# Group 1's norms in one block, weight stores at other dates, row statistics later, and the turns of normed rows issued by ScalarE

## The chip, the cores and the metric

The kernel runs on all 8 NeuronCores of one Trainium2 chip, one sequence of the prompt and 16 sequences of the decode batch on each. The cores exchange nothing; all run the same program on their own data and share the weights in HBM. The metric is the device time of the slowest core in microseconds (us). Three runs of the kernel before gave 1652.29, 1653.28 and 1669.46 us, a median of 1653.28.

## The reference, cut to what matters

One hybrid decoder layer on `x` (4096 tokens of 1024 columns on each core) and on 128 decode tokens:

```python
n = rmsnorm(h, ln_mix)
zq, zf, zi, zg, sq, sk, sv = split(n @ w_in)      # HGRN2 q, f, i, gate | attention q, k, v
o_hg  = hgrn2(zq, zf, zi, zg, state)              # chunked recurrence, per-head norm, gate
o_swa = sliding_window_attention(sq, sk, sv, sinks)   # window 128, one sink logit per head
h = h + concat(o_hg, o_swa) @ w_out
h = h + square(relu(rmsnorm(h, ln_mlp) @ w_up)) @ w_down
y = rmsnorm(h, ln_final)
```

`w_up` is 1024 x 4096 and `w_down` 4096 x 1024. All products run in bf16 with float32 sums. Outputs are `y`, the recurrent states and the key and value windows, for the prompt and for the decode tokens.

## The kernel before, in words

**Tiles and groups.** The 32 tiles of 128 tokens form 8 groups of 4 tiles. Group 8 is the decode batch (one tile). A group is worked on in three steps that belong to different periods: its input projection, its attention and recurrence, and its MLP.

**The plan.** `full_plan` makes one list of steps, each with a date, and sorts it. All five engine programs walk this one list and emit what is theirs of each step, so the dates set the order on every engine and nothing else does; waits on semaphores are put in where data or a buffer is needed. `prologue` holds groups 0 and 1 up to the first MLP; `period(p)` holds the MLP of group p (4 quarters of 8 `up` and 8 `dn` steps), the attention of group p+1, the norms and the input projection of group p+2. A position in a period is one product of 8 matmuls with 512 columns. In a period, positions 0 to 55 are quarters 0 to 2 and the last quarter's `up`; 56 to 63 are the output projection `out` of group p+1, 64 to 71 the last `dn`, and from 72 on comes the input projection (`zf`, `zq`, `zg`, `sq`, `sk`, then `zi` with `sv`).

**Norms and turns.** A norm has three steps: row statistics (`n1a`, `n2a`: square and sum, Ln, Exp on ScalarE, L847 to L853), the scaling (`n1s`, `n2s`: VectorE, L1112, into one of two buffers `xnb`), and the turn of the normed rows so that columns lie on partitions. In the prologue the turn is made by TensorE and copied by VectorE or ScalarE (`n1b`, `n2b`, L609, L1156). In the periods it is a DMA transpose (`n1t`, `n2t`, L1668), which SyncE issues on its queue. VectorE may not write an `xnb` buffer before the turn two rows earlier has landed.

**Weights.** 24 chunks of 1 MB (bf16) are used in each period through a ring of 6 buffers `s_wr`. A chunk comes either from `wall`, the float32 weights, with a cast, issued by GpSimd (L1554), or from `wbf`, the bf16 copy that the kernel itself has stored in HBM, issued by SyncE (L1641). `STORE_AT` says in which period a chunk of `w_up` (8 to 15) or `w_down` (16 to 23) is stored (L1651, SyncE); until then each of its loads is a cast. The store is issued after the chunk's first use of that period, and the next load into its buffer waits for it.

**Rows of x.** `xstage` loads group p+2's tiles for the statistics early in period p, into buffers that the stored `y` of group p-1 leaves. When a tile is scaled, `xload` (L1621, SyncE too) brings the tile of group p+1 into the same buffer as the residual, which the `out` step of that tile adds to (VectorE, L1120).

So SyncE's queue holds, in order: loads of x, loads and stores of weights, stores of `y` and the turns; a wait of one holds up all behind it. ScalarE evicts the `up` results (L997, L1003), the gates and the attention weights (L956), in the plan's order. PSUM has 3 banks for the dense products; TensorE (PE) stops when the bank three products back isn't evicted.

## Time and profile before

| | |
|---|---|
| median of 3 runs | 1653.28 us |
| the profiled execution, slowest core | 1650.83 us |
| its span (first to last instruction, core 0) | 1649.8 us |
| spans of the 8 cores | 1622.9 to 1649.8 us |
| PE busy | 1506.1 us (91%) |
| ScalarE, VectorE busy | 815.7 us (49%), 850.4 us (52%) |
| queue of casts (GpSimd) | 50.86 MB, 19.9% of 16 DMA engines' time |
| queue of all other DMAs | 242.69 MB, 47.4% |

The span is the time from the first to the last instruction of a core. A matmul row counts PE as busy also while it runs at a lower clock, so the granted clock stands beside it where it matters. The chain of waits is followed back from the last instruction. A DMA's time to landing runs from its issue to its semaphore.

### The profile page before, as it was taken

The numbers are of one execution on the slowest core, as the hardware profiler recorded it, in microseconds if no ns is written. First come the engines' busy times: TensorE is split into PE (matmuls) and PEld (weight loads), VectorE is DVE, ScalarE is ACT, GpSimd is POOL, SyncE is SP. The second block draws the span as 40 slices with busy tenths as digits, with TensorE's granted clock in tenths as the row PEclk, the third lists the DMA queues.
The fourth block names the chain that finished last, engine by engine and source line by source line (L and its number), as shares of the span: only waits on it lengthen the run. The fifth ranks groups of instructions, "written<-read, shape, count | busy, mean of one in ns | idle before, by whom it ended". The sixth has DMA issues, their size and how long they took to land.

```text
span 1649.8 us, 28215 instructions; the slowest of 8 cores (1622.9 to 1649.8 us)
## 1 busy us (share of the span) xinstructions
PE 1506.1 (91%) x8427; PEld 711.8 (43%) x8427; DVE 850.4 (52%) x1774; ACT 815.7 (49%) x1871; POOL 64.2 (4%) x115
## 2 busy tenths in 40 slices
PE   5677899999699999879999999999999988999997
PEld 2333344444244444334444444444444543445453
DVE  2547356536364475334755375537564385665223
ACT  4565664544454565415655356536554454453234
POOL 2000000000000000000000000000000021200000
PEclk9788999999799999989999999999999998999999
DMA  8914899749996489994887667554756368547321
GB/s 182 218 59 103 161 212 216 180 151 157 233 207 187 152 229 109 200 227 164 249 214 184 232 206 240 167 166 165 247 174 168 123 148 274 179 143 233 130 104 64
DMA packets 131791, 295.33 MB, mean 179 GB/s; under 512 B 67616, under 2 KB 93216, under 8 KB 105760
## 3 DMA queue, kind: packets, MB, share of 16 engines
q1 hardware_dynamic: 119680, 242.69, 47.4%
q0 software_dynamic: 11968, 50.86, 19.9%
q8 instruction: 75, 1.23, 0.3%
q14 instruction: 68, 0.56, 0.2%
HBM read 283.52 MB, written 48.63 MB: 201 GB/s over the span
## 4 chain that ended last, share of the span: by engine, by line
PE 72%; DMA 9%; ACT 6%; DVE 5%; issue 4%; SPq 3%; ACTq 0%; DVEq 0%; POOL 0%; POOLq 0%
PE pb L581 33%; PE pb L717 22%; PE pb L588 10%; DMA s_xres<-x 3%; DMA wbf<-s_wr 2%; SPq L1668 2%; ACT s_rl L997 1%; PE pb L597 1%; DMA s_hnT<-s_xnb 1%; ACT s_junk L847 1%; ACT s_Pr L956 1%; PE pb L698 1%; PE pb L650 1%; DVE s_xres L1170 1%; PE pb L834 1%
## 5 line engine op out<-in xcount | busy, mean ns | idle before, releaser
L581 PE MATMUL pb<-s_hnT,s_wr 128*128 128x512 bf16 x2048 | 469.7, 383 | 24.5 <-DVE s_xres L1120 19.3
L717 PE MATMUL pb<-s_wr,s_aT 128*128 128x512 bf16 x2048 | 470.8, 382 | 21.7 <-ACT s_aT L1003 12.1
L1120 DVE TENSOR_TENSOR s_xres<-pb,s_xres 128x512 f32<-128x512 f32 x320 | 218.5, 689 | 306.4 <-PE pb L717 207.1
L717 PEld LDWEIGHTS pb<-s_wr,s_aT 128*128 128x128 bf16 x2048 | 195.3, 98 | 263.8 <-issue 52.8
L581 PEld LDWEIGHTS pb<-s_hnT,s_wr 128*128 128x128 bf16 x2048 | 195.9, 99 | 256.9 <-issue 42.1
L997 ACT ACTIVATE s_rl<-pb 128x512 bf16<-128x512 f32 x256 | 152.4, 595 | 165.1 <-PE pb L581 162.6
L581 PE MATMUL pb<-s_XN,s_wr 128*128 128x512 bf16 x952 | 210.5, 382 | 5.4 <-DMA s_wr<-wall 4.7
L1003 ACT ACTIVATE s_aT<-s_rl 128x512 bf16<-128x512 bf16 x256 | 161.2, 630 | 26.4 <-ACT s_rl L997 1.5
L581 PEld LDWEIGHTS pb<-s_XN,s_wr 128*128 128x128 bf16 x952 | 93.4, 98 | 118.9 <-issue 9.9
L847 ACT ACTIVATE s_junk<-s_xres 128x1024 bf16<-128x1024 f32 x69 | 72.8, 1055 | 141.9 <-DVE s_xres L1120 81.8
L588 PE MATMUL pb<-s_wr,s_omT 128*128 128x512 bf16 x512 | 116.9, 389 | 7.7 <-DMA s_wr<-wbf 7.0
L956 ACT ACTIVATE s_Pr<-pb,s_mneg 128x128 bf16<-128x128 f32 x256 | 90.0, 363 | 61.7 <-DVE s_mneg L1261 61.7
L859 ACT ACTIVATE s_U<-pb 128x512 bf16<-128x512 f32 (+1 forms) x100 | 59.1, 596 | 78.3 <-PE pb L581 58.1
L1188 DVE CAST s_U<-pb 128x512 bf16<-128x512 f32 x32 | 21.9, 688 | 137.2 <-PE pb L581 136.5
L1112 DVE SCALAR_TENSOR_TENSOR s_xnb<-s_xres,s_rs,s_lnmix 128x1024 bf16<-128x1024 f32 x33 | 42.3, 1281 | 88.5 <-ACT s_rs L853 79.0
L588 PEld LDWEIGHTS pb<-s_wr,s_omT 128*128 128x128 bf16 x512 | 50.6, 100 | 70.9 <-issue 14.4
L859 ACT ACT_TABLE_LOAD x15 | 19.2, 1283 | 102.1 <-PE pb L581 102.1
L588 PE MATMUL pb<-s_wr,s_XN 128*128 128x512 bf16 (+2 forms) x448 | 63.4, 300 | 0.0
L1243 DVE COPY_PREDICATED pb<-s_before,pb 128x256 f32<-128x256 uint16 x124 | 46.8, 423 | 27.4 <-PE pb L650 27.4
L1554 POOL DMA_DIRECT2D s_wr<-wall x47 | 25.1, 535 | 842.0 <-PE pb L717 391.9
L1112 DVE SCALAR_TENSOR_TENSOR s_xnb<-s_xres,s_rs,s_lnmlp 128x1024 bf16<-128x1024 f32 x32 | 40.9, 1278 | 27.7 <-DMA s_hnT<-s_xnb 22.9
L1255 DVE TENSOR_REDUCE s_mx<-pb 128x2 f32<-128x256 f32 x128 | 48.4, 420 | 6.9 <-DVE pb L1243 0.5
(216 smaller groups left out, 1372.8 us busy)
## 6 DMA issues: line engine op xcount, KB each, us to landing
s_wr<-wbf SPq DMA_DIRECT2D x132, 1024.0 KB, 5.5
s_wr<-wall POOLq DMA_DIRECT2D x47, 1024.0 KB, 15.9
s_xres<-x SPq DMA_DIRECT2D x60, 512.0 KB, 8.9
wbf<-s_wr SPq DMA_DIRECT2D x23, 1024.0 KB, 11.3
y<-s_xres SPq DMA_DIRECT2D x32, 512.0 KB, 5.2
s_SGR<-st SPq DMA_DIRECT2D x16, 256.0 KB, 4.8
ss<-s_SGR SPq DMA_DIRECT2D x16, 256.0 KB, 3.9
s_wr<-wbf SPq DMA_DIRECT2D x6, 512.0 KB, 4.8
```

Of the source, the lines that this page charges most:

```text
L581: m = pe.matmul(PB[b][:, :], lhsT=W[:, k, col:col + 128], rhs=rhs[:, k, :], start=(k == 0), stop=(k == 7))
L588: m = pe.matmul(PB[b][:, 0:c1 - c0], lhsT=lhs[:, k, j * 128:(j + 1) * 128], rhs=W[:, k, c0:c1], start=(k == 0), stop=(k == 7))
L717: m = pe.matmul(PB[b][:, :], lhsT=aT[:, f, j * 128:(j + 1) * 128], rhs=W[:, f, :], start=(f == 0), stop=(f == 7))
L847: act.activation(out=junk[:, :], in_=xs_[:, :], func=AF.Square, accum_out=ssq[i][:, 0:1]).then_inc(s("ssq"), 1)
L859: act.activation(out=dst, in_=PB[b][:, cols], func=func, scale=scale).then_inc(s("free%d" % b), 1)
L956: m = act.activation(out=Pr[j % 2][:, hd, :], in_=PB[b][:, gg * 256 + 128:(gg + 1) * 256], func=AF.Exp, scale=0.125, bias=mneg[:, hd:hd + ...
L997: act.activation(out=r[:, :], in_=PB[b][:, :], func=AF.Relu).then_inc(s("free%d" % b), 1)
L1003: act.activation(out=aT[:, i, :], in_=r[:, :], func=AF.Square).then_inc(s("aT"), 1)
L1112: dve.scalar_tensor_tensor(out=xnb[r % NXB][:, :], in0=xs_[:, :], scalar=rs[norm_no[key] % NSTAT][:, 0:1], in1=ln[:, :], op0=ALU.mult, op1 ...
L1120: dve.tensor_tensor(out=h, in0=PB[b][:, :], in1=h, op=ALU.add).then_inc(s("free%d" % b), 1)
L1243: m = dve.copy_predicated(out=sc[:, :, 128:256], mask=before[:, :].bitcast(U16).unsqueeze(1).broadcast_to([128, 2, 128]), data=sc[:, :, 0: ...
L1255: m = dve.tensor_reduce(out=mx[:, hd:hd + 2], in_=PB[b].rearrange("p (g c) -> p g c", g=2)[:, :, 128:256], op=ALU.max, axis=mybir.AxisList ...
```

## The change

It edits tables of dates and moves one block of code.

- **Prologue.** Group 1's statistics, scalings and turns, which lay between the gate steps of group 0 and ahead of `zf` of group 1, stand in one block right behind `zq` of group 0, with group 0's `sq` products between the turns. All later steps of the prologue get other dates; its planned length goes from 129.0 to 121.0.
- **Stores.** `STORE_AT` has other periods: 6 chunks are stored in period 0 (14, 15, 19, 23, 18, 22), 6 in period 1 (8, 9, 16, 20, 12, 13), 2 in period 2 (10, 11), 2 in period 3 (17, 21). Before it was 4 in each (8, 9, 16, 20; 10, 11, 17, 21; 12, 13, 18, 22; 14, 15, 19, 23). Cast loads go from 48 to 40.
- **Row statistics.** In periods 0 to 4 `n1a` of tile j goes from position 13.5 + 11 j to 22.0 + 11 j, and `n1s`, `n1t` and `xload` of the tile with it. In period 5 it stays at 13.5.
- **Turns.** `n1t` and `n2t` (54 DMA transposes) are issued by ScalarE on its own queue instead of by SyncE, with the same waits. They stand 2.4 behind `n1a` (1.5 before) and 5.2 behind `out` (4.4 before).

```diff
-STORE_AT = {cid: (cid - 8) // 2 if cid < 16 else (cid - 16) % 4 for cid in range(8, NCH)}
+STORE_AT = {14: 0, 15: 0, 19: 0, 23: 0, 18: 0, 22: 0, 8: 1, 9: 1, 16: 1, 20: 1, 12: 1, 13: 1, 10: 2, 11: 2, 17: 3, 21: 3}
@@ prologue
     for j in range(G):
-        o = at + 11.0 + 2.2 * j
-        ev += [(o, ("n1a", 1, j)), (o + 1.6, ("n1s", 1, j)), (o + 3.1 if j < G - 1 else at + 22.0, ("n1b", 1, j))]
+        o = at + 16.5 + 1.9 * j
+        ev += [(o, ("n1a", 1, j)), (o + 1.6, ("n1s", 1, j)), (o + 4.5, ("n1b", 1, j))]
+    steps("sq", 0, (19.5, 21.5, 23.5, 25.5))
...
-    return ev, at + 129.0
+    return ev, at + 121.0
@@ period
-                       (pos + 3.6, ("n2s", p + 1, j)), (pos + 4.4, ("n2t", p + 1, j))]
+                       (pos + 3.6, ("n2s", p + 1, j)), (pos + 5.2, ("n2t", p + 1, j))]
...
-            o = at + 13.5 + 11.0 * j
+            o = at + (13.5 if p + 2 == NG - 1 else 22.0) + 11.0 * j
             ev += [(at + 8.2 + 0.8 * j, ("xstage", p + 2, j)), (o, ("n1a", p + 2, j)), (o + 1.4, ("n1s", p + 2, j)),
-                   (o + 1.5, ("n1t", p + 2, j)), (o + (10.0 if p + 2 == NG - 1 and j == 0 else 2.5), ("xload", p + 1, j))]
+                   (o + 2.4, ("n1t", p + 2, j)), (o + (10.0 if p + 2 == NG - 1 and j == 0 else 2.6), ("xload", p + 1, j))]
@@ act_program (the same block is taken out of sp_program)
+            elif k in ("n1t", "n2t"):
...
+                act.wait_ge(*on(("row", r)))
+                act.dma_start(out=dst, in_=xnb[r % NXB][:, :], transpose=True).then_inc(s("tr%d" % (r % NXB)), 16)
```

**Place 1**, PE from the program's start. L609 (L610 in the change) are the turns of normed rows, 8 matmuls to a tile, the first 32 being group 0's; `s_XN` holds group 0's turned rows, `s_aT` group 1's. Before:

```order
L609 MATMUL pb<-s_ident,s_xnb 128x128 x32
L581 MATMUL pb<-s_XN,s_wr 128x512 x64
L609 MATMUL pb<-s_ident,s_xnb 128x128 x32
L581 MATMUL pb<-s_aT,s_wr 128x512 x32
L581 MATMUL pb<-s_XN,s_wr 128x512 x40
```

The change:

```order
L610 MATMUL pb<-s_ident,s_xnb 128x128 x32
L582 MATMUL pb<-s_XN,s_wr 128x512 x72
L610 MATMUL pb<-s_ident,s_xnb 128x128 x8
L582 MATMUL pb<-s_XN,s_wr 128x512 x8
L610 MATMUL pb<-s_ident,s_xnb 128x128 x8
L582 MATMUL pb<-s_XN,s_wr 128x512 x8
L610 MATMUL pb<-s_ident,s_xnb 128x128 x8
L582 MATMUL pb<-s_XN,s_wr 128x512 x8
L610 MATMUL pb<-s_ident,s_xnb 128x128 x8
L582 MATMUL pb<-s_XN,s_wr 128x512 x8
```

The four `sq` products of group 0 (32 of the matmuls on `s_XN`) now lie before and between group 1's four turns, and `zf` of group 1 (on `s_aT`), which followed the turns, is not among these rows any more.

**Place 2**, SyncE's queue in period 2, from the stores of `y` to the third tile's `xload`. Before:

```order
L1718 DMA y<-s_xres 128x1024 x2
L1621 DMA s_xres<-x 128x1024 x4
L1668 DMA_TRANSPOSE s_XN<-s_xnb 128x8x128
L1621 DMA s_xres<-x 128x1024
L1668 DMA_TRANSPOSE s_XN<-s_xnb 128x8x128
L1621 DMA s_xres<-x 128x1024
L1651 DMA wbf<-s_wr 128x4096
L1641 DMA s_wr<-wbf 128x4096
L1651 DMA wbf<-s_wr 128x4096
L1668 DMA_TRANSPOSE s_XN<-s_xnb 128x8x128
L1621 DMA s_xres<-x 128x1024
```

The change:

```order
L1719 DMA y<-s_xres 128x1024 x4
L1637 DMA s_xres<-x 128x1024 x4
L1657 DMA s_wr<-wbf 128x4096 x4
L1667 DMA wbf<-s_wr 128x4096
L1637 DMA s_xres<-x 128x1024
L1657 DMA s_wr<-wbf 128x4096
L1667 DMA wbf<-s_wr 128x4096
L1657 DMA s_wr<-wbf 128x4096
L1620 DMA ks<-ck 16x15360
L1657 DMA s_wr<-wbf 128x4096
L1637 DMA s_xres<-x 128x1024
```

The transposes are gone from the queue, and the first store stands ahead of the first tile's `xload` instead of behind two transposes.

**Place 3**, ScalarE in period 3 around the third tile's turn. L1013 and L1019 evict an `up` product, L848 to L854 are the statistics, L972 the attention weights of two halves, L985 the square for the head norm. The change:

```order
L848 ACTIVATE s_junk,s_ssq<-s_xres 128x1024
L851 ACTIVATE s_tv<-s_ssq,s_epsc 128x1
L854 ACTIVATE s_rs<-s_tv 128x1
L972 ACTIVATE s_Pr,s_den<-pb,s_mneg 128x128 x4
L891 DMA_TRANSPOSE s_XN<-s_xnb 128x8x128
L972 ACTIVATE s_Pr,s_den<-pb,s_mneg 128x128 x4
L977 ACTIVATE s_es<-s_dsk 128x8
L1013 ACTIVATE s_rl<-pb 128x512
L1019 ACTIVATE s_aT<-s_rl 128x512
L985 ACTIVATE s_sqn<-pb 128x512
```

The transpose now stands between the two halves of a tile's attention weights, with the next `up` eviction behind it.

## Rows read from the trace of the kernel before

**Rows 1.** Spans and clocks of two cores.

```profile
core 0: 1649.8 us, clock 0.967
core 3: 1628.0 us, clock 0.973
```

**Rows 2.** Chain of waits, core 0: start us, us, what; the periods' first products, other landmarks.

```profile
193.08 6.85 PE pb L581 x24
...
373.30 5.18 PE pb L581 x24
...
572.12 5.18 PE pb L581 x24
...
777.28 5.18 PE pb L581 x24
...
889.25 13.81 PE pb L588 x64
...
916.88 29.35 PE pb L581 x136
...
955.00 5.18 PE pb L581 x24
```

**Rows 3.** Timeline of PE, the start: start us, us, instruction, idle before and releaser.

```profile
23.38 16.69 PE L581 MATMUL pb<-s_XN,s_wr 128*128 128x512 bf16 x64 [4.71 <-DMA s_wr<-wall]
...
59.20 1.01 PE L581 MATMUL pb<-s_aT,s_wr 128*128 128x512 bf16 x2 [2.46 <-DVE s_aT L1156]
```

**Rows 4.** The cast load issued at 34.60 (POOL), and its time to landing.

```profile
34.60 0.53 POOL L1554 DMA_DIRECT2D s_wr<-wall  x1 [21.13 <-DMA s_xres<-x]
...
DMA to landing us min/median/max: 11.2/11.2/11.2
```

**Rows 5.** Page, DMA queues: packets, MB, share of 16 engines.

```profile
q1 hardware_dynamic: 119680, 242.69, 47.4%
q0 software_dynamic: 11968, 50.86, 19.9%
```

**Rows 6.** Period 1's stall: ScalarE's and PE's timeline, and the chain.

```profile
424.91 1.06 ACT L847 ACTIVATE s_junk<-s_xres 128x1024 bf16<-128x1024 f32 x1 [27.88 <-DMA s_xres<-x]
...
428.88 3.26 PE L581 MATMUL pb<-s_hnT,s_wr 128*128 128x512 bf16 x8 [19.29 <-DVE s_xres L1120]
...
394.38 30.34 DMA s_xres<-x
```

**Rows 7.** Period 2: SyncE's transpose in the chain, and GpSimd's next cast load.

```profile
628.42 27.78 SPq L1668
...
701.03 0.53 POOL L1554 DMA_DIRECT2D s_wr<-wall  x1 [63.78 <-DMA wbf<-s_wr]
```

**Rows 8.** The same period on core 3: first products of periods 2 and 3.

```profile
570.65 5.18 PE pb L581 x24
...
754.83 5.18 PE pb L581 x24
```

**Rows 9.** Line L1668: duration of an issue in ns (min/median/max); landing of all 54.

```profile
L1668 SPq DMA_TRANSPOSE s_XN<-s_xnb x24: 1237/1858/27783, 227.2 to 1235.9; - x24
...
DMA to landing us min/median/max: 3.0/6.7/49.7
```

**Rows 10.** Period 3, ScalarE and VectorE around a tile's statistics, then its `xload` on SyncE.

```profile
871.46 0.20 ACT L853 ACTIVATE s_rs<-s_tv 128x1 f32<-128x1 f32 x1
...
875.35 1.28 DVE L1112 SCALAR_TENSOR_TENSOR s_xnb<-s_xres,s_rs,s_lnmix 128x1024 bf16<-128x1024 f32 x1
...
901.52 0.68 DVE L1120 TENSOR_TENSOR s_xres<-pb,s_xres 128x512 f32<-128x512 f32 x1
...
878.47 0.53 SPq L1621 DMA_DIRECT2D s_xres<-x  x1
```

**Rows 11.** Landing of that `xload`, and of one in period 0 (issued at 253.55).

```profile
DMA to landing us min/median/max: 8.2/8.2/8.2
...
DMA to landing us min/median/max: 23.6/23.6/23.6
```

More of the change, by code:

```diff
@@ L86, in prologue @@
     for j in range(G):
[L87 to L100 removed]
+        o = at + 16.5 + 1.9 * j
+        ev += [(o, ("n1a", 1, j)), (o + 1.6, ("n1s", 1, j)), (o + 4.5, ("n1b", 1, j))]
+    steps("sq", 0, (19.5, 21.5, 23.5, 25.5))
+    ev += gate_items(0, at + 24.5, 3.4, (0.0, 0.9, 2.2, 4.0))
+    steps("sk", 0, (28.0,))
+    steps("zi", 0, (31.5, 33.7, 35.9, 45.2))
+    steps("zf", 1, row(38.3, 4))
+    steps("zg", 0, row(50.9, 4))
+    steps("zq", 1, row(57.8, 4))
+    steps("sq", 1, (47.4, 49.1, 69.5, 72.0))
+    steps("sk", 1, (74.0,))
+    steps("zi", 1, (83.0, 86.0, 97.5, 100.0))
+    for j, b in enumerate((41.0, 61.5, 78.5, 95.5)):
+        late = {"ho": 58.6, "pv": 59.4} if j == 0 else {}
         ev += [(at + late.get(t[0], o), t) for o, t in att_items(0, j, b, ATT0)]
[L102 removed]
+    for j, o in enumerate((78.0, 90.5, 103.0, 110.0)):
         o += at
[L104 to L108 removed]
+        ev += [(o, ("out", 0, j, 0)), (o + 1.9, ("out", 0, j, 1)), (o + 4.5, ("n2a", 0, j)), (o + 6.4, ("n2s", 0, j)),
+               (o + 9.6, ("n2b", 0, j))]
+    for h, o in enumerate((99.5, 105.0, 110.5, 115.0)):
+        ev += [(at + o + d, (k, 1, h)) for k, d in (("ga", 0.0), ("gs", 0.9), ("ge", 2.4), ("gm", 4.2))]
+    steps("zg", 1, (107.0, 114.0, 116.0, 118.0))
+    return ev, at + 121.0
 def period(p, at):
@@ L144, in period @@
         for j in range(G):
[L145 removed]
+            o = at + (13.5 if p + 2 == NG - 1 else 22.0) + 11.0 * j
             ev += [(at + 8.2 + 0.8 * j, ("xstage", p + 2, j)), (o, ("n1a", p + 2, j)), (o + 1.4, ("n1s", p + 2, j)),
[L147 removed]
+                   (o + 2.4, ("n1t", p + 2, j)), (o + (10.0 if p + 2 == NG - 1 and j == 0 else 2.6), ("xload", p + 1, j))]
         if p + 2 == NG - 1:
             ev += [(at + 15.5, ("xstage", SG, 0)), (at + 19.6, ("n1a", SG, 0)), (at + 21.0, ("n1s", SG, 0)),
[L150 removed]
+                   (at + 22.0, ("n1t", SG, 0))]
         for kind, n in (("zf", 4), ("zq", 4), ("zg", 4), ("sq", 4), ("sk", 1), ("zi", 4)):
@@ L876, in act_program @@
                 C.put(("turned", "n2", g, j), "free%d" % b, n)
+            elif k in ("n1t", "n2t"):
+                g, j = t[1:]
+                key = (k[:2], g, j)
+                r = row_no[key]
+                if g == SG:
+                    dst = xnTS if k == "n1t" else hnTS
+                else:
+                    dst = (xnT if k == "n1t" else hnT)[:, 0:8, j * 128:(j + 1) * 128]
+                if k == "n1t" and g != SG:
+                    act.wait_ge(*full((("sv", g - 1, 3) if g > 2 else ("zg", 0, 3), "o")))
+                elif g != SG:
+                    act.wait_ge(*full((("up", g - 1, 3, 7), "o")))
+                act.wait_ge(*on(("row", r)))
+                act.dma_start(out=dst, in_=xnb[r % NXB][:, :], transpose=True).then_inc(s("tr%d" % (r % NXB)), 16)
+                C.at(("turned", k[:2], g, j), "tr%d" % (r % NXB), 16)
             elif k == "n1a":
@@ L1654, in sp_program @@
                 finals.append(("wst", u))
-            elif k in ("n1t", "n2t"):
-                g, j = t[1:]
-                key = (k[:2], g, j)
-                r = row_no[key]
-                if g == SG:
-                    dst = xnTS if k == "n1t" else hnTS
-                else:
-                    dst = (xnT if k == "n1t" else hnT)[:, 0:8, j * 128:(j + 1) * 128]
-                if k == "n1t" and g != SG:
-                    sp.wait_ge(*full((("sv", g - 1, 3) if g > 2 else ("zg", 0, 3), "o")))
-                elif g != SG:
-                    sp.wait_ge(*full((("up", g - 1, 3, 7), "o")))
-                sp.wait_ge(*on(("row", r)))
-                sp.dma_start(out=dst, in_=xnb[r % NXB][:, :], transpose=True).then_inc(s("tr%d" % (r % NXB)), 16)
-                C.at(("turned", k[:2], g, j), "tr%d" % (r % NXB), 16)
             elif k == "sv":
```

20 lines of the change are left out of this document (1 added, 19 removed).

## The prediction

> **What bounds the kernel now.** I read the spans first: core 0 sets the time with 1649.8 us, core 3 needs 1628.0 with the same program [rows 1]. Then the chain of waits, for the dates at which each period's first product starts [rows 2]. Period 3 lasts 955.00 - 777.28 = 177.7 us, and PE is in the chain nearly all of it: that is what a period costs when nothing is late. The prologue ends at 193.08. Period 1 lasts 198.8 and period 2 205.2, so 21.1 and 27.5 us are lost there; core 3's period 2 lasts 754.83 - 570.65 = 184.2 [rows 8]. So the dense products bound the kernel, and what an edit can win is in the prologue and in periods 1 and 2. What is lost where:
>
> Prologue: the first 64 products end at 23.38 + 16.69 = 40.1, and the next dense one starts at 59.20 [rows 3]. In these 19.1 us PE only turns group 1's four tiles.
>
> Period 1: ScalarE sits 27.88 us at the statistics of group 3's first tile until its x lands, 30.3 us after the issue, and PE stops for 19.29 [rows 6].
>
> Period 2: SyncE needs 27.78 us to issue one transpose at 628.42. The weight stores are queued behind it, and GpSimd's next cast waits 63.78 us for a store to free its buffer [rows 7]. On core 3, which loses 6.5 us there, things go nearly to plan.
>
> **The change part by part.** The sum is made against the profiled execution (1650.83 us); the median of the runs is 2.45 us above it.
>
> *Prologue.* Group 0's `sq` products now stand between the turns. They need the third weight chunk, which is issued at 34.60 and lands 11.2 us later, at 45.8 [rows 4]; its issue hangs on x, which the change leaves alone. From there 4 `sq` products and 4 turns follow: a product of 8 takes 29.35 / 17 = 1.73 us [rows 2], and a turn, 8 matmuls of 128 columns, no more than that: between 7 and 14 us, to about 57 with 11. Before, PE stood at 59.20 with these four products still to do: 2 + 4 x 1.73 = 9 us ahead, and the statistics in one piece on ScalarE save some more changes of tables. The rest of the prologue is a chain of attention tiles that the new dates start earlier by as much. I take -10. Ends: 0, if the attention chain of the last tile sets the end whatever stands before it, and -19, the whole gap.
>
> *Row statistics later.* Positions 0 to 55 take 889.25 - 777.28 = 112 us, 2.0 us each [rows 2], so 8.5 positions are 17 us. At equal landing of x, ScalarE's wait of 27.88 would shrink to 11 and PE's stop of 19.29 to about 2. But the DMA work in front of it grows, next point.
>
> *Stores and casts.* A cast costs 19.9% of 1649.8 us over 47.5 MB-loads, 6.9 us of all 16 engines; a MB on the other queue at most 47.4% over 242.69 MB, 3.2 us [rows 5]. Eight casts fewer free 8 x (6.9 - 3.2) = 30 us, which counts only where DMA is behind. By period: period 0 has the same 16 casts with 6 stores instead of 4, but now in its second half; it ran at its length with 4 in front, so 0. Period 2 has 4 casts and 2 stores instead of 8 and 4: 21 us less. Period 1 has 10 casts and 6 stores instead of 12 and 4, and they come early: by the time x is asked for, 4 of the loads that were copies are casts (15 us) and up to 3 stores (10 us) are in the queues. If x lands 9 us later for it, PE's stop in period 1 is 2 + 9 = 11 instead of 19: -8. Ends: -17, and 19.3 + 25 - 17 = 27, which is +8.
>
> *Turns off SyncE.* The 27.78 us issue no longer holds up stores; with that and the 21 us less of DMA work, period 2 should look like period 3, which carries 4 casts with 4 stores at full pace. I leave it 4 us of loss out of 27.5: -23. Ends: -27, and 0.
>
> *Turns on ScalarE.* Each issue takes 1.24 us at least [rows 9], 54 times, 67 us of an engine that is busy for half of the span; and ScalarE now waits for the scaled row. In the row of period 3 the statistics end at 871.7 and VectorE scales from 875.35 to 876.6 [rows 10]: ScalarE would stand there for 5 us, then issue. 28 of the turns (and one of the decode tile) lie in `out` and the last `dn`, where ScalarE has only statistics: 0. Of a group's four `n1t`, three fall into `dn` or `out` stretches as well and one into `up`, where three PSUM banks forgive about 3.5 us. I take 1 us for a period, 6 in all: +6. Ends: 0, and 24 x (5 + 1.2 - 3.5) = +65 if none is hidden. What waits behind such a turn is the second half of the attention weights and the next `up` eviction, and PE for both.
>
> *x as residual, later.* The fourth tile's `xload` is issued at 878.47 and lands 8.2 us later; its `out` sum comes at 901.52 [rows 10, 11]. Its statistics move from position 46.5 to 55, behind the last `up`, so 15 us: issue 893.5, landing 901.7. It just arrives. Period 0 is the exception, where a landing took 23.6 us [rows 11]. +3 for the five periods; ends 0 and 5 x 4 = +20.
>
> Sum: -10 - 8 - 23 + 6 + 3 = -32; 1650.83 - 32 = 1618.8, and with the 2.45 to the median **1621 us**.
>
> The page "DMA: Bandwidth & Descriptors" of the Trainium skill, section "Issuing engines are not separate DMA queues", says that DMAs of all issuers share the same 16 engines, and that another issuer saves only the time to issue. By that rule the long landing of period 2's turns would stay when ScalarE issues them; that is the rival of the stall that stays, below.
>
> **The rivals.**
>
> *Blocked ScalarE (slower).* The long issue is not SyncE's affair but comes from the DMA load: one issue took 27.78 us where the median is 1.86 [rows 9]. On ScalarE it stops the evictions, and after 3.5 us PE: 24.3 us each. Place: the first `n1t` of periods 0, 1 and 2. Three such: -32 + 73 = +41, 1694 us. Against it: the issue was long only with y, x and other turns ahead of it in SyncE's queue, and ScalarE's holds nothing but turns. From two such issues on the time is about that of before (-32 + 49), from three slower. The skill's page just named says, in "Queues, rings and completion order", that SP and ACT each have their own ring on the same engines but no descriptor generator of their own; no row here shows either, and the chance of this rival goes by the issue times alone.
>
> *Period 1 gets worse.* Casts and stores in front make x land later than the 17 us cover: +8 instead of -8, 1637 us. For it: the landing of 30.3 us came with fewer casts in front.
>
> *The stall of period 2 stays.* The slow turns themselves (landing up to 49.7 us [rows 9]) hold the two `xnb` buffers, whoever issues them: 1644 us. Core 3 without the long landing and core 0 with it run the same queue, so the landing may be the cause and the queue only its victim. Against: the lighter DMA load.
>
> *The prologue gains nothing*, since the last attention tile sets its end: 1631 us.
>
> *Late residuals*: 4 us in each of five periods: 1638 us.
>
> **How the numbers follow.** Forecast 0.40; blocked ScalarE 0.12; period 1 worse 0.17; period 2 stays 0.12; prologue 0.11; late residuals 0.08. One per cent is 16.5 us and about what a measurement can tell: faster is below 1637, slower above 1670. Faster: 0.40 + 0.11 + 0.08 of period 1 + 0.02 of period 2 + 0.03 of the residuals = 0.64. Slower: blocked ScalarE, 0.12. Within: the rest, 0.24. Range 1604 to 1654: downward from 1621 by the ends of prologue and period 1 (-9 and -9 more), upward to the stall that stays with 10 us of ScalarE's cost on top; outside are blocked ScalarE and a few hundredths below.
>
> **What would show it.** First product of period 0 near 183 instead of 193.08; period 1 near 190 long with ScalarE's wait for x about 20 us; period 2 below 184, with no wait of GpSimd above 30 us for a store; periods 3 and 4 at 178 to 180, the excess being ScalarE's turns; every issue of a turn on ScalarE below 4 us. A turn of over 10 us on ScalarE with a PE gap behind it would prove the slower rival, a landing above 40 us with short issues the stall that stays.

## The result and the profile after

The changed kernel takes 1717.73 us (median of 4 runs; before, beside it: 1656.42). The ratio is 1.0325, with a 95% interval of 1.0218 to 1.0432: 3.3% slower where 2% faster was forecast, and above the range. One of the four runs (1848.88 us) was in a slower state that shows in single executions of most kernels here, before and after, so the ratio is of the other three (1702.08 to 1722.48 us). The profiled execution's slowest core is core 5 with a span of 1711.9 us; the others need 1661.9 to 1699.5. The page's lines on it, with the DMA queues (q10 is ScalarE's):

```profile
span 1711.9 us, 28219 instructions; the slowest of 8 cores (1661.9 to 1711.9 us)
...
PE 1523.1 (89%) x8427; PEld 713.5 (42%) x8427; DVE 851.1 (50%) x1774; ACT 812.3 (47%) x1867; POOL 59.6 (3%) x107
...
q1 hardware_dynamic: 63808, 236.91, 43.0%
q0 software_dynamic: 10816, 42.47, 15.5%
q10 hardware_dynamic: 57024, 14.16, 8.2%
```

The casts fell from 50.86 to 42.47 MB [rows 5]. The transposes are 14.16 MB in 57,024 packets, nearly half of all packets for a twentieth of the bytes.

First products of the periods give their lengths. Before is core 0 of its profile, [rows 2] carried on to period 6; after is core 5, and core 6 beside it. A mean is over the eight cores of the profile:

| period | start of 0 | 0 | 1 | 2 | 3 | 4 | 5 |
|---|---|---|---|---|---|---|---|
| before, core 0 | 193.1 | 180.1 | 198.8 | 205.2 | 177.7 | 177.7 | 192.2 |
| before, mean | 191.1 | 180.3 | 197.6 | 197.5 | 177.7 | 177.8 | 191.3 |
| after, core 5 | 185.3 | 206.9 | 195.3 | 190.5 | 194.9 | 194.9 | 204.6 |
| after, core 6 | 188.4 | 193.5 | 194.2 | 180.4 | 192.5 | 187.9 | 202.3 |
| after, mean | 187.3 | 202.4 | 192.4 | 189.0 | 190.5 | 189.1 | 202.8 |

From core 0 before to core 5 after the prologue gives 8 us and period 2 gives 15; in the mean of the cores it is 4 and 9. The loss is in periods 0, 3, 4 and 5, which were not behind before. Periods 3 and 4, at their full pace before, are 17 us longer each on core 5, 13 and 11 in the mean.

**Period 3, core 5.** ScalarE's timeline in the `out` stretch; L848 to L854 are the statistics, L891 a turn's issue:

```profile
905.05 1.23 ACTq L891 DMA_TRANSPOSE s_hnT<-s_xnb  x1
...
908.50 1.23 ACTq L891 DMA_TRANSPOSE s_hnT<-s_xnb  x1
...
911.83 0.20 ACT L854 ACTIVATE s_rs<-s_tv 128x1 f32<-128x1 f32 x1
912.23 15.57 ACTq L891 DMA_TRANSPOSE s_hnT<-s_xnb  x2
```

SyncE's timeline in the same stretch, then VectorE's and PE's:

```profile
907.60 2.05 SPq L1657 DMA_DIRECT2D s_wr<-wbf  x2
916.23 0.56 SPq L1654 DMA_DIRECT2D s_wr<-wbf  x1
```

```profile
925.20 1.29 DVE L1128 SCALAR_TENSOR_TENSOR s_xnb<-s_xres,s_rs,s_lnmlp 128x1024 bf16<-128x1024 f32 x1 [11.69 <-DMA s_hnT<-s_xnb]
```

```profile
927.24 7.75 PE L718 MATMUL pb<-s_wr,s_aT 128*128 128x512 bf16 x24 [9.41 <-DVE s_xres L1136]
```

The landing of the turn issued at 908.50, by its line in the trace (L891, that one instruction):

```profile
DMA to landing us min/median/max: 16.5/16.5/16.5
```

The issues take 1.23 us (the 15.57 are two issues with the wait for the row between them). ScalarE is not held up by issuing. The first turn lands in 3.1 us; the second flies with two weight copies of 1 MB that SyncE issues at 907.60, and needs 16.5 us. VectorE may not write its `xnb` buffer before, waits 11.69 us, and its sums behind that keep the PSUM banks full: PE stops for 9.41. Before, on core 0, the first three turns landed in 3.1, 6.7 and 9.8 us beside the same copies and at nearly the same dates, in one queue: SyncE issued a copy at 901.48, the second turn at 901.96 and the next copy at 903.45. It is so on all cores: in periods 3 to 5 the second and third `n2` turn of a group land in 14.1 us in the median of 48 (6.1 to 20.1), against 6.8 (5.9 to 11.4) before. The stop costs more than its length, since the clock goes with it. Windows of 25 us of the change (columns: PE, PEld, DVE, ACT and POOL busy, granted clock in full speeds, DMA share, GB/s):

```profile
885.00:910.00 25.00, 25.00 (x124) 11.38 (x123) 11.40 (x16) 15.59 (x32) 0.00 (x0) 1.00 0.52 160
910.00:935.00 25.00, 15.59 (x62) 6.36 (x60) 6.94 (x9) 1.65 (x4) 0.00 (x0) 0.80 0.92 125
935.00:960.00 25.00, 25.00 (x117) 11.33 (x116) 2.75 (x4) 11.17 (x16) 0.00 (x0) 1.00 0.49 169
```

In the middle one PE runs 62 matmuls instead of some 120, partly at the lower of the clock's two levels (1.2 GHz): a mean of 0.80 against 1.00 (2.4 GHz) on either side. The DMA engines are busy to 0.92 there and move less than in the calm windows. The sum over core 5 (waiting instruction, whom it waited for: us, times, longest):

```profile
DVE s_xnb L1128 <- DMA s_hnT<-s_xnb: 71.5, 6, 14.8
...
PE pb L718 <- DVE s_xres L1136: 68.4, 7, 12.9
```

Six of these seven stops lie in the `out` and last `dn` stretches, one in each of the periods 0 to 5. The DMA view of the 20 us around it (bytes in MB, share of 16 engines), first the change from 905 to 925, then before from 898 to 918, the same place:

```profile
DMA packets 3045, 2.81 MB, mean 141 GB/s; under 512 B 2717, under 2 KB 2788, under 8 KB 2788
...
q10 hardware_dynamic: 2685, 0.67, 54.1%
q1 hardware_dynamic: 359, 2.13, 48.3%
```

```profile
DMA packets 5605, 4.78 MB, mean 239 GB/s; under 512 B 4279, under 2 KB 5209, under 8 KB 5209
...
q1 hardware_dynamic: 5604, 4.76, 81.5%
```

A turn is 57024 / 54 = 1056 packets. So in 20 us one queue got four turns (4279 small packets) and some 3.7 MB of other data through, and two queues two and a half turns (2685) and 2.13 MB. A transpose's packet took 0.541 x 16 x 20 us / 2685 = 64 ns in the mean. The shares of the two queues add up to 102.4%, so packets of both are under way on one engine at the same time, and such a time is not the engine's for this packet alone.

**Period 0, core 5.** Here a turn falls beside a cast and a weight store. The turn of group 2's third tile is issued at 285.54, the cast at 287.17, the store at 287.63; they land in 34.7, 32.1 and 32.7 us. VectorE waits 11.00 us for the turn's buffer, and later for a residual row, which SyncE could issue only at 331.49, behind weight loads:

```profile
338.22 1.29 DVE L1136 TENSOR_TENSOR s_xres<-pb,s_xres 128x512 f32<-128x512 f32 x2 [14.14 <-DMA s_xres<-x]
```

PE stops for 8.65 and 10.28 us, and the period is 27 us longer.

### The profile page after: what moved, and what is told of

It is laid out like the page before. It is cut to its first block, busy times and chain, and to the rows that moved or that the text cites. A ratio compares the mean times of both kernels' runs of the same rounds, so it can differ in the third digit from the quotient of the medians.

```text
span 1711.9 us, 28219 instructions; the slowest of 8 cores (1661.9 to 1711.9 us)
## 1 busy us (share of the span) xinstructions
PE 1523.1 (89%) x8427; PEld 713.5 (42%) x8427; DVE 851.1 (50%) x1774; ACT 812.3 (47%) x1867; POOL 59.6 (3%) x107
## 3 DMA queue, kind: packets, MB, share of 16 engines
q0 software_dynamic: 10816, 42.47, 15.5%
q10 hardware_dynamic: 57024, 14.16, 8.2%
q8 instruction: 75, 1.23, 0.3%
## 4 chain that ended last, share of the span: by engine, by line
PE 65%; DMA 14%; ACT 9%; issue 6%; DVE 4%; SPq 1%; ACTq 1%; DVEq 0%; POOL 0%; POOLq 0%
PE pb L582 30%; PE pb L718 20%; PE pb L589 8%; DMA s_hnT<-s_xnb 6%; ACT s_rl L1013 3%; DMA wbf<-s_wr 2%; DMA s_xres<-x 2%; ACT s_Pr L972 2%; ACT s_junk L848 2%; PE pb L598 1%; DMA s_wr<-wall 1%; PE pb L699 1%; PE pb L651 1%; ACT s_aT L1019 1%; PE pb L835 1%
## 5 line engine op out<-in xcount | busy, mean ns | idle before, releaser
L718 PE MATMUL pb<-s_wr,s_aT 128*128 128x512 bf16 x2048 | 487.0, 390 | 92.2 <-DVE s_xres L1136 68.4
L582 PEld LDWEIGHTS pb<-s_hnT,s_wr 128*128 128x128 bf16 x2048 | 195.3, 99 | 242.3 <-issue 28.6
L1013 ACT ACTIVATE s_rl<-pb 128x512 bf16<-128x512 f32 x256 | 152.6, 596 | 174.6 <-PE pb L582 161.3
L1019 ACT ACTIVATE s_aT<-s_rl 128x512 bf16<-128x512 bf16 x256 | 161.7, 632 | 26.4 <-ACT s_rl L1013 1.5
L582 PEld LDWEIGHTS pb<-s_XN,s_wr 128*128 128x128 bf16 x952 | 93.6, 99 | 120.3 <-issue 12.9
L589 PE MATMUL pb<-s_wr,s_omT 128*128 128x512 bf16 x512 | 119.9, 396 | 13.5 <-DVE s_xres L1136 8.6
L972 ACT ACTIVATE s_Pr<-pb,s_mneg 128x128 bf16<-128x128 f32 x256 | 90.6, 367 | 75.5 <-DVE s_mneg L1277 52.4
L848 ACT ACTIVATE s_junk<-s_xres 128x1024 bf16<-128x1024 f32 x69 | 72.7, 1054 | 96.6 <-DVE s_xres L1136 71.3
L1002 ACT CAST s_omT<-pb 128x512 bf16<-128x512 f32 x32 | 18.6, 582 | 92.0 <-PE pb L699 92.0
L972 ACT ACTIVATION_READ_ACCUMULATOR s_Pr<-pb,s_mneg 128x1 f32 x256 | 52.9, 207 | 0.0
## 6 DMA issues: line engine op xcount, KB each, us to landing
s_wr<-wbf SPq DMA_DIRECT2D x6, 512.0 KB, 12.4
```

The costliest lines, as they stand in the source:

```text
L582: m = pe.matmul(PB[b][:, :], lhsT=W[:, k, col:col + 128], rhs=rhs[:, k, :], start=(k == 0), stop=(k == 7))
L589: m = pe.matmul(PB[b][:, 0:c1 - c0], lhsT=lhs[:, k, j * 128:(j + 1) * 128], rhs=W[:, k, c0:c1], start=(k == 0), stop=(k == 7))
L718: m = pe.matmul(PB[b][:, :], lhsT=aT[:, f, j * 128:(j + 1) * 128], rhs=W[:, f, :], start=(f == 0), stop=(f == 7))
L848: act.activation(out=junk[:, :], in_=xs_[:, :], func=AF.Square, accum_out=ssq[i][:, 0:1]).then_inc(s("ssq"), 1)
L972: m = act.activation(out=Pr[j % 2][:, hd, :], in_=PB[b][:, gg * 256 + 128:(gg + 1) * 256], func=AF.Exp, scale=0.125, bias=mneg[:, hd:hd + ...
L1013: act.activation(out=r[:, :], in_=PB[b][:, :], func=AF.Relu).then_inc(s("free%d" % b), 1)
```

## The experiments

**Theory A**: a turn on a queue of its own flies beside the copies and casts of other queues instead of in line with them, and lands late; the rest follows by the `xnb` buffers, VectorE and PE. **Its rivals**: later statistics, with the residual rows and turns they push into the next stretch, or the new dates of the stores, cost the time whoever issues the turns; or ScalarE itself is held up. 15 kernels were run. "p3" is the length of period 3; in the expectations e5, e6 and e8 are numbers 6, 7 and 11 here. A mean is over the eight cores of one profile.

### 1. The change with its turns issued by SyncE

```diff
@@ act_program -> sp_program, the whole block of n1t and n2t
-                act.dma_start(out=dst, in_=xnb[r % NXB][:, :], transpose=True)...
+                sp.dma_start(out=dst, in_=xnb[r % NXB][:, :], transpose=True)...
```

> The whole change, but with the 54 turns issued by SyncE again (at the change's dates). Theory A (turns on a queue of their own fly beside the weight copies of SyncE's queue and then land in 15 to 20 us instead of 3 to 8; VectorE waits for their buffer, PE for VectorE): periods 3 and 4 are back at about 178 us, every n2 turn lands within 10 us, and the time is about 1630 us, below the kernel before, since the earlier first product of period 0 (185 instead of 193 us) stays. Theory B (the later row statistics push the last n1 turn against the n2 turns): periods 3 and 4 stay at about 195 us and the time near 1710. Theory C (ScalarE's own waits and issues cost it): also 1630, but then in e2 the landings are short.

Ratio 1.0016 (0.999 to 1.0042), 1652.84 us. On the slowest core (6) the periods are 209.0, 187.0, 181.0, 180.7, 182.3, 196.8. The loss of periods 3 to 5 is gone but for some 3 to 5 us each. That of period 0 is not: 187.3 to 209.0 us over the cores, 195.3 in the mean, against 180.3 before and 202.4 in the change; so the 1630 us of the expectation were missed. The issuer is worth 1.0325 / 1.0016 = 1.031, some 51 us, spread over all periods (5 to 10 us in the mean of each), and something else lengthens period 0 as well.

### 2. The kernel before with its turns issued by ScalarE

```diff
-                       (pos + 3.6, ("n2s", p + 1, j)), (pos + 4.4, ("n2t", p + 1, j))]
+                       (pos + 3.6, ("n2s", p + 1, j)), (pos + 5.2, ("n2t", p + 1, j))]
@@ sp_program -> act_program: the block of n1t and n2t
```

> The kernel before with one part of the change alone: the turns issued by ScalarE, at the change's offsets (n1t 2.4 behind n1a, n2t 5.2 behind out). Theory A: the second and third n2 turn of each group land in 15 to 20 us, each period is about 17 us longer (195 instead of 178), and the time is 1656 + 5 x 17, about 1730 us, less what periods 1 and 2 win. Theory B: about 1660, landings as before. Theory C: about 1730 too, but with landings below 10 us and ScalarE late instead.

Ratio 1.0818 (1.0732 to 1.0903), 1793.4 us: alone this part costs 8%. Core 2's periods are 197.8, 242.1, 205.2, 207.9, 187.0. Line L890, its turns from 300 to 1000 us (count | issue in ns, min/median/max), then their landings:

```profile
L890 ACTq DMA_TRANSPOSE s_hnT<-s_xnb x16: 1247/1368/8388, 326.3 to 999.8; - x16
L890 ACTq DMA_TRANSPOSE s_XN<-s_xnb x13: 1249/1918/16452, 304.3 to 938.9; - x13
DMA to landing us min/median/max: 3.0/13.9/60.9
```

Over all its 54 turns the median landing is 10.7 us, against 6.7 before [rows 9], and one takes 60.9. The second and third `n2` turn of periods 3 to 5 land in 13.1 us in the median of the eight cores (4.0 to 20.2). In period 3 the turns at 894.18, 916.81 and 938.85, which fly beside its casts, land in 31.9, 54.4 and 43.4 us. Most is lost in period 1, which has 12 casts: 234.5 us in the mean against 197.6 before.

In this kernel ScalarE is held up too: a single issue reaches 16.5 us here and 28.1 on core 4. ScalarE's timeline of core 2 in period 0, then PE's:

```profile
274.01 8.06 ACTq L890 DMA_TRANSPOSE s_XN<-s_xnb  x1
282.23 0.60 ACT L1012 ACTIVATE s_rl<-pb 128x512 bf16<-128x512 f32 x1 [7.71 <-issue]
```

```profile
283.69 0.59 PE L717 MATMUL pb<-s_wr,s_aT 128*128 128x512 bf16 x1 [7.69 <-ACT s_aT L1018]
```

PE's stops of over 2 us in periods 0 to 5 add up, in the mean of the cores, to about 39 us for ScalarE and 57 for VectorE's sums. In the change they are under 1 us for ScalarE and 51 for the sums. So theory C, ScalarE itself held up, is a real cost with the old stores, and next to none in the change.

### 3, 4 and 5. One part alone: prologue, statistics, stores

```diff
@@ 3: prologue of the change only    @@ 5: STORE_AT of the change only    @@ 4, statistics only:
-            o = at + 13.5 + 11.0 * j
+            o = at + (13.5 if p + 2 == NG - 1 else 22.0) + 11.0 * j
```

> The kernel before with the change's prologue alone. All theories: the first product of period 0 at about 185 instead of 193 us, periods as before, about 1648 us. If the earlier start shifts the weight loads against other transfers, period 0 to 2 may differ by 10 us either way.

> The kernel before with the later row statistics alone (n1a at position 22 + 11 j in periods 0 to 4, turns by SyncE). Theory A: period 1's stop at x shrinks from 19 us to a few us, periods 3 and 4 stay at 178 to 180, time 1635 to 1650. Theory B: periods 3 and 4 at 195, time about 1700 or more.

> The kernel before with the change's STORE_AT alone. Period 2, with 4 casts and 2 stores instead of 8 and 4, falls from 205 to about 185 us; period 1 gets its casts early and x later: 198 becomes up to 215. Time 1640 to 1650; if period 1 takes back all that period 2 gives, 1655.

| alone | ratio | periods 0 to 3 |
|---|---|---|
| prologue, core 7 | 0.9976 (0.9953 to 1.0) | 180.0, 194.8, 211.8, 177.8 |
| statistics, core 3 | 0.9962 (0.993 to 0.9994) | 181.2, 201.5, 189.9, 184.7 |
| stores, seven of 8 cores | 0.9908 (0.9865 to 0.9952) | 180 to 183, 191 to 194, 179 to 187, 178 to 179 |

The new prologue starts period 0 at 187.2 us in the mean instead of 191.1, 4 us earlier; period 2's stall remains and takes them back (203.7 against 197.5 in the mean). The late statistics alone leave period 0 at 181 on six cores, but it is 188.0 on core 2 and 204.0 on core 6, where a turn lands in 48.5 us and PE stops 16.8 us for a weight copy. They also make period 3 longer, 182 to 187 us on all cores, where 178 to 180 was expected. The stores are the largest gain of the three, most of it in period 2 (182.9 in the mean). On the eighth core of that run (0) period 0 is 204.1: its turns beside the casts land in 30.9, 35.0, 17.8 and 36.4 us, where core 1 of the same run has 9.2, 10.8, 3.5 and 12.5. So even with SyncE as issuer a turn among casts can go either way.

### 6 to 9. The change, turns kept on ScalarE: what must not fly beside them

Four ways to take the three weight copies of the `out` stretch off the turns, each an edit of the change:

```diff
@@ 6: SyncE stands still at each n2t's place until it has landed (the first two copies still fly)
+            elif k == "n2t" and t[1] < NG:
+                sp.wait_ge(*on(("turned", "n2") + t[1:]))
@@ 7: ScalarE issues the copies of chunks 0 and 2;   @@ 8: of chunks 1 and 3
+                act.dma_start(out=WR[slot][:, :], in_=wbf_d[cid]).then_inc(s("wa%d" % slot), 16)
@@ 9: all three copies go behind the fourth turn's landing
+            if inside and t[0] == "wload" and winfo[t[1]][3] == "copy":
+                held.append(t)
...
+            if k == "n2t" and t[1] < NG and t[2] == 3:
+                sp.wait_ge(*on(("turned", "n2") + t[1:]))
```

> The whole change, turns on ScalarE; but at each n2 turn's place SyncE waits until that turn has landed before it issues what is behind it, so the two or three weight copies of the out stretch no longer fly beside the turns. Theory A (copies of another queue slow the turns): n2 turns land in 3 to 8 us, PE's stop of about 10 us in the out stretch of periods 3 and 4 is gone, these periods fall from 195 to about 180 us, and the time from 1718 to about 1660, unless the copies that come later are missed by PE (then a wait for s_wr<-wbf of some us takes its place). Theory C (ScalarE's queue as such is slow with two turns in it): landings stay at 15 to 20 us, periods at 195.

> The whole change, turns on ScalarE, but ScalarE issues also the copies of chunks 2 and 0 (the two that SyncE issues ahead of the n2 turns, 1 MB each), so they lie in the same queue as the turns, at the same date. Theory A: the turns queue behind or between them in order and land in 3 to 10 us, periods 3 and 4 fall to about 180 us, time about 1660. If it is the mere load on the 16 DMA engines (theory D), not the second queue, that slows the turns, landings stay at 15 to 20 us and periods at 195.

> The whole change, turns on ScalarE, and the copies of chunks 1 and 3, which fly beside the second and third n2 turn, issued by ScalarE too (e6 had moved chunks 2 and 0, which are issued earlier). Theory A: the same bytes at the same date but in one queue; the n2 turns land in 3 to 10 us as they did behind copies in SyncE's queue before, periods 3 and 4 at 180 to 185, time 1665 to 1680. Theory D (the load of the DMA engines, whatever the queue): landings 15 to 20 us and periods at 190 to 195, time as the change's.

> The whole change, turns on ScalarE; the three weight copies that SyncE issued between the first and the fourth n2 turn of each group (chunks 1, 3, 5; e5 held none of the first two) are issued only when the fourth turn has landed. Theory A (two queues with packets at the same time): all n2 turns land in 3 to 5 us, ScalarE's third and fourth issue no longer waits, PE's stop in the out stretch vanishes and periods 3 and 4 are 178 to 182 us; time 1660 to 1670. Theory C (ScalarE's queue as such): landings stay above 10 us and periods at 190 to 195.

The landings are those of the second and third `n2` turn: in period 3 of the core named, and of the 48 in periods 3 to 5 of all cores.

| | ratio | in p3 | median (range) of 48 | p3, p4 | their means |
|---|---|---|---|---|---|
| before, core 0 | | 6.7, 9.8 | 6.8 (5.9 to 11.4) | 177.7, 177.7 | 177.7, 177.8 |
| the change, core 5 | 1.0325 | 16.5, 15.2 | 14.1 (6.1 to 20.1) | 194.9, 194.9 | 190.5, 189.1 |
| 1, turns by SyncE, core 6 | 1.0016 | 7.5, 6.4 | 7.6 (5.6 to 9.6) | 180.7, 182.3 | 180.9, 182.7 |
| 6, copies still beside the first turns, core 7 | 1.0315 (1.0233 to 1.0398) | 13.8, 10.9 | 11.6 (7.1 to 17.4) | 190.2, 191.8 | 188.4, 188.4 |
| 7, chunks 0 and 2 by ScalarE, core 1 | 1.0302 (1.0252 to 1.0353) | 18.1, 16.6 | 13.6 (6.3 to 18.1) | 194.1, 187.7 | 189.2, 187.4 |
| 8, chunks 1 and 3 by ScalarE, core 1 | 1.0126 (1.0084 to 1.0169) | 6.6, 4.3 | 6.5 (3.3 to 9.4) | 182.1, 184.2 | 183.1, 184.1 |
| 9, no copy beside them, core 2 | 0.9954 (0.9921 to 0.9987) | 3.0, 3.7 | 3.1 (3.0 to 5.0) | 182.8, 179.6 | 181.0, 179.8 |

Numbers 6 and 7 missed their aim. In 6 the wait is over when the first turn has landed: SyncE then issues its two copies (921.46 us on core 7), and the second turn, issued at 921.67, flies with them, so its ratio says nothing for or against A. In 7 I chose the wrong chunks: those of 0 and 2 are issued before the turns anyway (877.94 and 885.39 on core 1), while 1 and 3 (897.01) fly with the second (897.59). Number 8 is that edit on the right chunks: copies and turns in one queue, whose issuer is ScalarE. In the same 20 us of its period 3 (895 to 915 on core 1) 4288 small packets and 4.03 MB in all go through, at 202 GB/s, where the change had 2717 and 2.81 MB at 141. Periods 3 and 4 fall by 13 and 11 us (7 and 5 in the mean); its ratio stays above 1 for a period 0 of 221.6 us on that core, 207.3 in the mean (experiment 13 is on that). In 9 nothing flies beside the turns, and they land in 3 us; no core has a PE stop of over 3 us in the `out` stretches of periods 1 to 5. PE's timeline of 9, core 2, at the place where the change stops:

```profile
889.81 10.31 PE L718 MATMUL pb<-s_wr,s_aT 128*128 128x512 bf16 x47
899.95 5.34 PE L582 MATMUL pb<-s_XN,s_wr 128*128 128x512 bf16 x24
```

There is no idle time in brackets, and the granted clock of that core from 865 to 940 us is 1.00. Together 1, 8 and 9 show A for these stretches from three sides: other issuer, same queue, nothing beside. Number 8 also refutes theory D, as its load is the same at nearly the same dates and only the queue differs. They clear the issuing itself as well: ScalarE issues all turns in 9, whose ratio is just below 1. What the DMA engines do with the packets of two queues to make them slow is not shown.

### 10. The other direction: the kernel before, copies of chunks 0 to 3 by GpSimd

```diff
+                elif cid < 4:
...
+                    pool.dma_start(out=WR[slot][:, :], in_=wbf_d[cid]).then_inc(s("wp%d" % slot), 16)
```

> The kernel before, turns on SyncE, but the copies of chunks 0 to 3 are issued by GpSimd, which has nothing else to do in periods 3 to 5. Theory A: now these copies fly on another queue than the turns, so the second and third n2 turn land in 15 to 20 us instead of 7 to 10, and periods 3 and 4 get 10 to 17 us longer (190 to 195). Theory C (ScalarE's issue is at fault): landings as before, periods at 178.

One run, 1669.16 us. The second and third `n2` turn of periods 3 to 5 land in 10.5 us in the median of the eight cores (8.7 to 14.8), against 6.8 before, though ScalarE issues none of them. Periods 3 and 4 are 180.6 and 186.8 us on core 1, 183.8 and 179.4 on core 0, 182.0 and 181.0 in the mean, against 177.7. The sign is A's; the landings and the periods fall short of the forecast (15 to 20 us, 190 to 195 us), and a time of one run says no more.

### 11 and 12. Mending the change: other dates with the turns on SyncE

```diff
@@ 11: experiment 1, late statistics in period 1 only
+            o = at + (22.0 if p == 1 else 13.5) + 11.0 * j
@@ 12: besides, 8 stores in period 0, 4 in period 1, 4 in period 2
```

> The change with the turns on SyncE, and the later row statistics in period 1 only. All theories: period 0's new stops at x in its out stretch (17 to 29 us in e1) vanish or shrink to under 8 us since its residual loads go back to the earlier date; period 1 keeps about 190, period 2 to 4 about 178 to 184; time about 1653 - 20 - 8 = 1625 us. If period 0's stops come from the six stores in its second half, they stay and the time is about 1645.

> As e8 (turns on SyncE, later statistics in period 1 only), with stores at other dates: chunks 12 to 15, 18, 19, 22, 23 in period 0, chunks 8, 9, 16, 20 in period 1, chunks 10, 11, 17, 21 in period 2. Period 1 has 8 casts and 4 stores instead of 10 and 6, so the wait of 17 to 18 us for a cast (s_wr<-wall) that e8 shows in period 1 of the slow cores should go: period 1 about 185 on all cores, time about 1630. If the two more stores in period 0 disturb the residual rows of x there, period 0 takes it back and the time stays at 1645.

Ratios 0.9956 (0.9928 to 0.9984) and 0.996 (0.9936 to 0.9983): no better than the stores alone. Number 11 did what it was for: period 0 is 183.8 to 187.2 us, 185.4 in the mean, where experiment 1, with later statistics in period 0 too, has 195.3. So with the new stores the later statistics cost 10 us there. But it brought a late cast in period 1 on core 7 (PE stops 18.2 us at 468 for a chunk from `wall`), and number 12, with 8 stores in period 0, a period 0 of 209.6 there and 209.1 on core 4. Both keep the change's new dates of the turns (0.8 to 0.9 later), and periods 3 and 4 of 180 to 182 us on the core named, as experiment 1, where the stores alone have 178 to 179.

### 13. What lengthens period 0

Experiment 9 once more, with period 0's statistics at their old dates:

```diff
+            o = at + (13.5 if p + 2 == NG - 1 or p == 0 else 22.0) + 11.0 * j
```

> The change with the turns on ScalarE's queue, SyncE's three copies behind the fourth n2 turn's landing (as in the run before with that edit: ratio 0.9954, period 0 201.0 us on its slowest core and 186.1 on another), and now the statistics of period 0 at their old dates (13.5 + 11 j). The later dates of periods 1 to 4 stay. If the late statistics and the residual rows behind them are what makes period 0 long, it falls to 181 to 188 us on every core and the time to about 1635 us (ratio 0.985 to 0.99). If it is the turns that lie beside casts (16 casts and 6 stores in period 0, landings of over 30 us), period 0 stays at 190 to 201 us and the ratio at 0.993 to 0.997.

Ratio 0.9992 (0.9961 to 1.0024), 1653.77 us; period 0 is 207.3, 207.3, 203.6, 213.6 and 187.3 us on cores 0, 1, 2, 3 and 7, 200.1 in the mean of all (195.7 in experiment 9). The first outcome is refuted: early statistics don't cure it. The second has the right sign, and the period is longer still than it said. On core 3 the fourth turn (290.79), two casts (291.51, 293.94) and a store (300.77) fly together. The DMA view from 291 to 341:

```profile
DMA packets 2503, 6.04 MB, mean 121 GB/s; under 512 B 1710, under 2 KB 1710, under 8 KB 1921
...
q10 hardware_dynamic: 1608, 0.40, 81.0%
q0 software_dynamic: 278, 2.06, 31.8%
q1 hardware_dynamic: 615, 3.56, 19.6%
...
s_wr<-wall POOLq DMA_DIRECT2D x2, 1024.0 KB, 46.8
```

PE's timeline, where it then waits for a cast:

```profile
335.56 3.57 PE L718 MATMUL pb<-s_wr,s_aT 128*128 128x512 bf16 x8 [18.66 <-DMA s_wr<-wall]
```

The turn lands in 52.0 us, the casts in 43.7 and 50.0. A transpose's packet takes 0.81 x 16 x 50 / 1608 = 403 ns in the mean here, against 64 in the change's stretch above and 0.312 x 16 x 20 / 4224 = 24 in experiment 9's (882 to 902 us, 31.2% for 4224 packets); the three queues' shares add up to 132%, so this too is time shared with others' packets. Turns on ScalarE are thus enough for a long period 0, with the new stores (this run) and with the old ones (experiment 2: 193.5 to 214.5 us, 200.3 in the mean, against 180.3).

Late statistics with the new stores are enough too, with SyncE as issuer (experiment 1 against 11), but on one core only through the same pile: on core 6 of experiment 1 the third turn, a cast and a store issued from 287.3 to 290.3 land in 29.3, 31.8 and 34.2 us. On the other seven no turn of period 0 takes over 20 us. There it is the order in SyncE's queue: on core 0 loads that need their buffers wait 20.5 us for the store issued at 286.92 and 9.8 us for the one issued at 307.93, and the fourth turn, which the later statistics put behind them, is issued at 318.36, though VectorE scaled its rows at 303.48. VectorE waits 13.40 us for that turn's buffer, and PE stops for 11.3.

### 14 and 15. The parts that gain, together

```diff
@@ 14: the kernel before with the change's prologue and STORE_AT.  15: besides,
+            o = at + (18.0 if p == 1 else 13.5) + 11.0 * j
```

> The kernel before with two parts of the change, the new prologue and the new STORE_AT; statistics, turns and their dates as before. The stores alone had ratio 0.9908 (period 0 180 to 183 us on seven cores, 204 on one; period 1 191 to 194; period 2 179 to 187), the prologue alone 0.9976 with the first product of period 0 some 7 us earlier. If the parts add up: first product of period 0 at 184 to 186, periods as with the stores alone, ratio 0.986 to 0.990, about 1635 us. If the earlier start only moves the same DMA work closer together (the loads and casts of period 0 are then asked for 7 us earlier than they can land), period 0 grows by what the prologue gives: ratio 0.991 to 0.995.

> The run beside it (new prologue, new STORE_AT) with one number more: the statistics of period 1 alone at 18.0 + 11 j instead of 13.5 + 11 j, half of the change's shift. Period 1 was 191 to 194 us with the stores alone, since ScalarE waits for x. If x is late there by its landing, 4.5 positions are 9 us and period 1 falls to 183 to 186 us, ratio 0.981 to 0.985. If the later residual rows or the casts (6 stores and 10 casts in that period) set the stop instead, period 1 stays at 190 or more and the ratio is that of the run beside it.

| | median | ratio | period 0 starts | periods 0 to 4 |
|---|---|---|---|---|
| 14, core 0 | 1631.96 us | 0.9853 (0.9821 to 0.9884) | 187.8 | 184.1, 197.3, 186.5, 178.8, 177.7 |
| 15, core 2 | 1628.52 us | 0.9839 (0.9804 to 0.9874) | 184.8 | 181.3, 184.7, 178.5, 177.9, 177.9 |
| 15, core 7 (its slowest) | | | 187.8 | 182.0, 198.5, 187.4, 179.8, 177.7 |

The two parts add up (1 - 0.0024 - 0.0092 = 0.9884 was the sum of them; 0.9853 is at least that), and both kernels beat the one before, by 1.5%, and the change. In 15 ScalarE's wait for x in period 1 falls to 3.8 to 7.8 us over the cores (19.0 to 24.5 in 14) and PE's stop there from 10.4 to 15.9 us to 3.9 to 7.9. The shortest, ScalarE on core 2:

```profile
409.46 1.06 ACT L848 ACTIVATE s_junk<-s_xres 128x1024 bf16<-128x1024 f32 x1 [3.80 <-DMA s_xres<-x]
```

On core 7, though, a cast comes late in period 1 (PE stops 8.93 us), and the slowest core decides. The intervals of 14 and 15 overlap; that 15 is the faster is not shown.

## Why the prediction was wrong

**Turns on ScalarE, +6, ends 0 and +65: the step that failed.** Beside experiment 1 this part costs 3.1%, some 51 us, where I took 6. That the size falls inside my ends is chance, for the upper end was made of something else. I had priced the 1.24 us of an issue and ScalarE's stand for the scaled row; the issues did stay at 1.23 us in the median, with 4.4 at most on core 5. What I took over unpriced was the landing, the 6.7 us of [rows 9], as if it belonged to the transpose; it belonged to SyncE's order, in which the copies stood behind or between the turns. With two queues the second and third `n2` turn need 14.1 us instead of 6.8, VectorE waits for their `xnb` buffer, and PE for VectorE. The `out` stretch, where I wrote "ScalarE has only statistics: 0", is where each period's stop now lies. The missing question was: which DMAs stand beside this one in its queue now, and with which would it fly alone?

**The rivals.** *Blocked ScalarE* had the right sign, but is not what the change lost by: PE's stops for ScalarE are under 1 us in the mean of its cores. Its sign did show in period 0: one issue took 15.1 us on core 3 and one 12.4 on core 7, with PE stops of 11.3 and 10.6 us beside them. There VectorE had released PE, after waits of its own for a residual row (13.6 us) and for the buffer of an earlier turn (12.9). With the old stores the rival is real (experiment 2, some 39 us), so my argument against it, that a queue of turns alone does not make an issue long, was wrong. *The stall of period 2 stays* asked the right thing, whether the landing would be long whoever issues, but placed it where the load was heavy before. *Period 1 gets worse* did not come true: PE's stop for x in period 1 is gone on all eight cores, where I forecast 2 + 9 us, yet on core 5 the stop for the turns puts 10.22 us in its place. In the mean period 1 gains 5 us (-8 was forecast).

**The rule of the Trainium skill** ("DMA: Bandwidth & Descriptors", "Issuing engines are not separate DMA queues") says that the DMAs of all issuers run on the same 16 engines and interleave, and that several issuers save only the issue. An issue takes some 1.23 us at least here, on SyncE as on ScalarE, and that is all that the move saves SyncE. That DMAs of two queues interleave fits what the change pays for: at the same place one queue moved 239 GB/s and two moved 141. I used the rule for one rival in one period, and not against the change's main edit.

**Prologue, -10: right in mechanism, too large.** It is -8 from core 0 before to core 5, and -4 in the mean of the cores (191.1 to 187.3). The `sq` products do stand between the turns. PE's timeline of the change at the start:

```profile
45.16 1.89 PE L582 MATMUL pb<-s_XN,s_wr 128*128 128x512 bf16 x8
47.12 0.61 PE L610 MATMUL pb<-s_ident,s_xnb 128*128 128x128 bf16 x8
...
65.77 3.62 PE L582 MATMUL pb<-s_aT,s_wr 128*128 128x512 bf16 x16
```

A turn takes 0.61 us, and the block is done at 54.2 (57 was forecast). That is some 12 us ahead of the kernel before, which had these four products still to do at 59.20; where the rest of the lead is lost on the way to period 0 was not followed. Alone the part was worth 0.24%.

**Stores and turns off SyncE in period 2, -23.** Period 2 is 190.5 on core 5 and 180.4 on core 6, -15 and -25 against core 0 before; the mean fell by 9, from 197.5 to 189.0. The stores do this, not the turns off SyncE: the stores alone bring 179 to 187 us, 182.9 in the mean, with all turns on SyncE. The 27.78 us issue goes with the slow landings, as the rival had it: before, the six cores where a turn takes 48 to 54 us have an issue of 26 to 31 us, the two where none takes over 24 have none over 6.3. I had credited the sum to two parts, one of which had no share.

**Stores in period 0, 0: near. Late residuals, +3: mis-sized, and only together with the stores.** Period 0 is 27 us longer on core 5, 22 in the mean. The new stores with the new prologue leave it at 180 to 184 us (experiment 14), and alone at 180 to 183 on seven cores and 204.1 on one. Late statistics on top of them cost 10 us (195.3 in experiment 1, 185.4 in 11), where I had put 4 at most for a period; turns on ScalarE on top of both 7 more (202.4). Each part was priced by itself. The late rows were priced by their landing, and not by what stands ahead of them in SyncE's queue: loads that wait up to 20 us for a store to free their buffer. The residual row that waited 14.14 us is issued behind such a load.

**Open** is what decides between 15 and 50 us when a turn falls among casts. In experiment 14 the fourth turn (289.24) and the second cast (287.49) are 1.8 us apart and land in 15.3 and 16.1 us; in 13, 0.7 us apart, in 52.0 and 43.7. Two cores of one run differ as much. Open as well is why period 4 takes 182 us in experiments 1, 11 and 12 and 177.7 in 14. The later dates of the turns are what these three have in common, but they were not tried alone.

## What to carry to other kernels

When a DMA moves to another issuer, list what stands before and behind it in the old queue: that order was a schedule, and the move gives it up. Price the landing beside its new neighbours, not only the issue, above all for small-packet transposes whose source buffer someone waits for. And try the parts of a bundled change apart: here two of four parts gave 1.5% together, and one took 3% and more. Read all cores before a difference between two of them is called an effect: period 0 starts 4 us apart on the cores of one and the same run (189.2 to 193.3 before).
